# Differential attention: half of the value projection moved into the loop over heads, heads turned in the bank of their values, all rotations before the loop

### What does this kernel compute?

```python
def project(h, rotate):
    q, k, v = jnp.split(h @ w_in, 3, axis=-1)
    q = q.reshape(B, T, H, 2, d) * (d ** -0.5)      # H = 8, d = 64
    k = k.reshape(B, T, H, 2, d)
    if rotate:                                       # latent tokens only
        q, k = _apply_rope(q, cos, sin), _apply_rope(k, cos, sin)
    return q, k, v.reshape(B, T, H, 2 * d)
def attend(q, k, v):
    s = jnp.einsum('bqhjd,bshjd->bhjqs', q, k)
    p = jax.nn.softmax(s, axis=-1)
    a = p[:, :, 0] - lam_full * p[:, :, 1]
    o = jnp.einsum('bhqs,bshe->bqhe', a, v)
    return _rms(o) * subln_g * (1.0 - lam_init)
```

### What was edited?

The second pair of value chunks (heads 4 to 7) leaves `diff_v`. Its 64 groups of three matmuls are made in `diff_attn`, some at most steps from 1 to 29, behind the step's score and in bank 7 (`fill`, `FILL_STEPS`, four fills of 16 groups); ScalarE copies each full bank to `vd` (`filled`, at steps 4, 13, 21 and 29). Heads are therefore turned in the bank of their values (5 or 6), and written to a new tile `head_out` instead of `xh` and `xl`, which the fills still read. The values of head h wait until head h - 2 is written out of that bank. The weight splits that stood in `diff_v` move to steps 4, 15 and 32, their rests to steps 4, 16 and 33. The exchange of `qk` rows starts after each pair of `diff_qk`; six rotations come in `diff_qk`, ten in `diff_v`. Squares move ahead of `turn_out` in their step, and the mean, scale, turn and write-out of a head one step forward.

```diff
+AT_VALUES = (TURN_LAG + 3, TURN_LAG + 4)
+AT_SQUARE, AT_HI = TURN_LAG + 5, TURN_LAG + 9
+AT_MEAN, AT_SCALE, AT_LO = TURN_LAG + 5, TURN_LAG + 6, TURN_LAG + 9
+AT_TURN = TURN_LAG + 9
+FILL = 2 * DT
+FILL_STEPS = ((1, (4, 4, 4, 4)), (6, (2,) * 8), (15, (3, 2, 2, 2, 2, 2, 3)), (23, (3, 2, 2, 2, 2, 2, 3)))
+AT_FILLED = {4: 0, 13: 1, 21: 2, 29: 3}
+AT_SPLIT, AT_REST = {4: (-1, 1), 15: (0, 0), 32: (0, 1)}, {4: (-1, 1), 16: (0, 0), 33: (0, 1)}
+ROPES_AT = (6, 12, 2 * DH)
...
+            head_out = sb("head_out", [P, 2 * DH, TOK], F32R, where=g)
...
@@ POOL, diff_v
-                    for s in range(2):
-                        pool.wait_ge(evac[s], 2 * (ph["sa"], ph["sb"])[s])
                     for g in range(4):
+                        for s in range(2):
+                            pool.wait_ge(evac[s], 2 * ((ph["sa"], ph["sb"])[s] - 3 + g))
@@ ScalarE, diff_attn
+                    def filled(f):
+                        s, b = divmod(f, 2)
+                        tile_done((values["sa"], values["sb"])[s] + 1, s, b, 2 * (values["q"] + 1) + s)
+                        nc.scalar.copy(vd[:, 2 * b:2 * b + 2, (2 + s) * CW:(3 + s) * CW],
+                                       pt[:, SUM, :].rearrange("p (a c) -> p a c", a=2)).then_inc(evac[s], 1)
...
                     for v in range(V_STEPS):
+                        if AT_SQUARE <= v < AT_SQUARE + 4 * DH and (v - AT_SQUARE) % 4 == 0:
+                            square_o((v - AT_SQUARE) // 4)
                         if TURN_LAG <= v < V + TURN_LAG:
                             turn_out((v - TURN_LAG) // 2, (v - TURN_LAG) % 2)
+                        if v in AT_FILLED:
+                            filled(AT_FILLED[v])
                         if 0 < v < V:
                             exps(v // 2, v % 2)
+                        if v in AT_SPLIT:
+                            pair, s = AT_SPLIT[v]
+                            split(q0 + pair, s, late=late)
+                        if AT_HI <= v < AT_HI + 4 * DH and (v - AT_HI) % 4 == 0:
+                            hi_o((v - AT_HI) // 4)
@@ VectorE, diff_qk, diff_v
+                        if i == 3:
+                            dve.wait_ge(rope_landed, 16)
+                            for r in range(ROPES_AT[0]):
+                                rope(r)
                         rest(2 * (q0 + i + 1) + 1, 1)
...
+                    for r in range(ROPES_AT[0], ROPES_AT[1]):
+                        rope(r)
+                    rest(2 * (q0 + 1), 0, late=late)
+                    for r in range(ROPES_AT[1], ROPES_AT[2]):
+                        rope(r)
@@ VectorE, diff_attn
                     for v in range(V_STEPS):
+                        if AT_LO <= v < AT_LO + 4 * DH and (v - AT_LO) % 4 == 0:
+                            lo_o((v - AT_LO) // 4)
...
-                        if v == 4:
-                            rest(2 * q0 + 1, 1)
+                        if v in AT_REST:
+                            pair, s = AT_REST[v]
+                            rest(2 * (q0 + pair) + s, s, late=late)
@@ TensorE
             def turn_head(h):
                 pe.wait_ge(o_scaled, h + 1)
-                if h:
-                    pe.wait_ge(x_ready, head_x + h)
...
-                    ins = nc.tensor.transpose(pt[:, SUM, cut], tmp[:, 2 + h % 2, cut], ident)
+                    ins = nc.tensor.transpose(pt[:, 5 + h % 2, cut], tmp[:, 2 + h % 2, cut], ident)
...
+                    def fill(f, a, b):
+                        s, half = divmod(f, 2)
+                        if a == 0:
+                            if half == 0:
+                                pe.wait_ge(lo_ready, 2 * (2 * (before["q"] + 1) + s + 1))
+                            if f:
+                                was, t = divmod(f - 1, 2)
+                                pe.wait_ge(evac[was], 2 * ((before["sa"], before["sb"])[was] + 1) + t + 1)
+                        for i in range(a, b):
+                            n, k = 2 * half + i // DT, i % DT
+                            ins = value_products(pt[:, SUM, (n % 2) * CW:(n % 2 + 1) * CW], s, n, k)
...
                         if g == 0 and h >= 2:
-                            pe.wait_ge(o_scaled, h - 1)
+                            pe.wait_ge(x_ready, head_x + h - 1)
...
                     for v in range(V_STEPS):
                         if 0 < v < V:
                             score(v // 2, v % 2)
+                        fills(v)
                         if TURN_LAG <= v < V + TURN_LAG:
                             turn_probs((v - TURN_LAG) // 2, (v - TURN_LAG) % 2)
-                        if TURN_LAG + 2 <= v < V + TURN_LAG + 2 and (v - TURN_LAG) % 2 == 0:
-                            values((v - TURN_LAG) // 2 - 1)
+                        for g in range(2):
+                            if AT_VALUES[g] <= v < AT_VALUES[g] + 4 * DH and (v - AT_VALUES[g]) % 4 == 0:
+                                values(2 * ((v - AT_VALUES[g]) // 4) + g)
                         if AT_TURN <= v < AT_TURN + 4 * (DH - 2) and (v - AT_TURN) % 4 == 0:
                             turn_head((v - AT_TURN) // 4)
```

More of the change, by code:

```diff
@@ L213, in trunk @@
         with ExitStack() as g:
+            head_out = sb("head_out", [P, 2 * DH, TOK], F32R, where=g)
+        with ExitStack() as g:
             xn = sb("xn", [P, 2, TT, D], F32R, where=g)
@@ L764, in _ @@
                 elif kind == "diff_v":
-                    dst, count = vd, 2
                     act.wait_ge(lam_step, 2)
                     nc.scalar.activation(lam_e, lam2, ACT.Exp).then_inc(lam_exp, 1)
[L768 to L780, removed]
+                    for s in range(2):
+                        for b in range(2):
+                            tile_done(s0[s], s, b, 2 * q0 + s)
+                            nc.scalar.copy(vd[:, 2 * b:2 * b + 2, s * CW:(s + 1) * CW],
+                                           pt[:, 2 * s + b, :].rearrange("p (a c) -> p a c", a=2)).then_inc(evac[s], 1)
+                            if s == 1 and b == 0:
+                                exps(0, 0)
+                        if s == 0:
+                            split(q0 + 1, 0, late=late)
                 elif kind == "diff_attn":
@@ L1251, in _ @@
                 elif kind == "diff_v":
-                    count = 2
                     dve.wait_ge(lam_exp, 1)
@@ L1503, in score @@
                 nk, k0 = (TOK, 0) if g == 0 else (CTX, LAT)
+                if g == 0 and b == 0:
+                    pe.wait_ge(roped, DH + h + 1)
                 if u:
@@ L1750, in turn_probs, with fills @@
                         ins.then_inc(probs_turned, 1)
+                    before = ph["before"]
+                    def fill(f, a, b):
[9 more added lines that the diff above has]
+                            ins = value_products(pt[:, SUM, (n % 2) * CW:(n % 2 + 1) * CW], s, n, k)
+                        if b == FILL:
+                            ins.then_inc((first_tile_done[s], chunk_done)[half], 1)
+                    def fills(v):
+                        for f, (first, counts) in enumerate(FILL_STEPS):
+                            if first <= v < first + len(counts):
+                                a = sum(counts[:v - first])
+                                fill(f, a, a + counts[v - first])
                     def values(u):
@@ L1762, in values @@
                         ins.then_inc(pv_done, 1)
-                    for s in range(2):
-                        pe.wait_ge(evac[s], 2 * s0[s])
-                    pe.wait_ge(roped, 16)
+                    pe.wait_ge(evac[1], 2 * (before["sb"] + 1))
                     for v in range(V_STEPS):
```

82 lines of the change are left out of this document (33 added, 49 removed).

### Where does the old version spend its time?

How to read it: one execution, slowest core, us unless ns; L and a number is a source line. 1 busy time by engine, 2 the same in 40 slices (tenths; PEclk the granted TensorE clock), 3 DMA queues, 4 the chain that set the end, 5 groups by cost and what they waited for, 6 DMA issues and landing times.

```text
span 1881.5 us, 27442 instructions
## 1 busy us (share of the span) xinstructions
PE 1841.5 (98%) x9984; PEld 1580.3 (84%) x9984; DVE 1185.8 (63%) x1898; ACT 688.2 (37%) x1152; POOL 150.0 (8%) x228
## 2 busy tenths in 40 slices
PE   8999999999989999999999999999999999989997
PEld 6888888898976888888889888888898899978886
DVE  6877773355378478777423787763258655667764
ACT  4432232233358342232222332322235333545542
POOL 0010100100301201100000111100000000010000
PEclk9999999999999999999999999999999999989998
DMA  8465643335420146665333566642333222645553
GB/s 323 151 205 193 197 155 99 97 111 162 135 68 1 52 133 211 195 191 184 109 94 94 180 195 195 195 144 84 105 121 131 85 88 92 194 140 189 189 168 124
DMA packets 81886, 271.85 MB, mean 144 GB/s; under 512 B 9489, under 2 KB 14865, under 8 KB 81809
## 3 DMA queue, kind: packets, MB, share of 16 engines
q1 hardware_dynamic: 62354, 201.58, 32.6%
q0 software_dynamic: 19456, 69.22, 12.1%
HBM read 267.62 MB, written 1.05 MB: 143 GB/s over the span
## 4 chain that ended last, share of the span: by engine, by line
PE 91%; DVE 5%; issue 2%; ACT 2%; DMA 0%; POOL 0%; POOLq 0%; SPq 0%; DVEq 0%; ACTq 0%
PE pt L1435 20%; PE pt L1438 20%; PE pt L1436 20%; PE pt L1410 9%; PE pt L1409 4%; PE pt L1630 2%; PE pt L1845 2%; PE pt L1847 2%; PE pt L1846 2%; DVE wl L860 1%; PE pt L1634 1%; PE pt L1508 1%; PE pt L1729 1%; PE pt L1730 1%; PE pt L1731 1%
## 5 line engine op out<-in xcount | busy, mean ns | idle before, releaser
L860 DVE TENSOR_TENSOR wl<-raw,wh 128x1024 fp32r<-128x1024 f32 (+2 forms) x394 | 432.3, 1136 | 407.2 <-ACT wh L571 403.2
L1435 PE MATMUL pt<-xh,wh 128*128 128x512 f32 (+1 forms) x1312 | 494.4, 377 | 0.2 <-DVE wl L860 0.2
L1436 PE MATMUL pt<-xh,wl 128*128 128x512 f32 (+1 forms) x1312 | 493.5, 376 | 0.0
L1438 PE MATMUL pt<-xl,wh 128*128 128x512 f32 (+1 forms) x1312 | 492.2, 376 | 0.0
L571 ACT CAST wh<-raw 128x1024 fp32r<-128x1024 f32 (+2 forms) x394 | 364.0, 970 | 273.1 <-PE pt L1438 148.5
L872 DVE CUSTOM_DVE_ANT_0 pt<-modw,raw 128x1024 f32<-128x1024 f32 x256 | 305.8, 1256 | 10.1 <-DMA modw<-in_mod_rows 10.1
L1438 PEld LDWEIGHTS pt<-xl,wh 128*128 128x128 f32 x1312 | 246.9, 188 | 45.1
L1435 PEld LDWEIGHTS pt<-xh,wh 128*128 128x128 f32 x1312 | 246.9, 188 | 44.8 <-issue 0.4
L1436 PEld LDWEIGHTS pt<-xh,wl 128*128 128x128 f32 x1312 | 246.9, 188 | 44.7
L720 ACT CAST uh<-tmp 128x512 f32 (+3 forms) x88 | 49.8, 568 | 288.1 <-DVE tmp L1164 279.7
L1435 PE MATMUL pt<-uh,wh 128*128 128x512 f32 x396 | 154.0, 389 | 0.0
(11 more groups left out here) (222 smaller groups left out, 2771.9 us busy)
## 6 DMA issues: line engine op xcount, KB each, us to landing
raw<-in_ffn_w SPq DMA_DIRECT2D x238, 512.0 KB, 4.0
modw<-in_mod_rows POOLq DMA_DIRECT2D x128, 512.0 KB, 4.6
raw<-in_ret_w_in SPq DMA_DIRECT2D x48, 512.0 KB, 4.4
raw<-in_diff_w_in SPq DMA_DIRECT2D x24, 512.0 KB, 4.5
raw<-in_ffn_w SPq DMA_DIRECT2D x32, 256.0 KB, 3.9
raw<-in_ret_w_out SPq DMA_DIRECT2D x16, 512.0 KB, 4.2
region<-in_mod_rows SPq DMA_DIRECT2D x8, 512.0 KB, 13.9
region<-in_mod_start SPq DMA_DIRECT2D x8, 512.0 KB, 14.7
```

The lines of the kernel that those rows point to most:

```text
L860: nc.vector.tensor_tensor(flat(wl[:, s, cut]), raw[:, raw_slot(late, s, p), 0:part_rows * CW], flat(wh[:, s, cut].bitcast(F32)), ALU.subtr ...
L1435: nc.tensor.matmul(bank, w_hi[:, k, cut], hi(k), start=a, stop=False)
L1436: nc.tensor.matmul(bank, w_lo[:, k, cut], hi(k), start=False, stop=False)
L1438: return nc.tensor.matmul(bank, w_hi[:, k, cut], lo(k), start=False, stop=b)
```

### What were the times without the change?

| | |
|---|---|
| Time, median of 3 runs (lowest to highest) | 1882.33 us (1881.70 to 1883.78) |
| Profiled execution, its own time | 1883.57 us |
| Its span, first to last instruction | 1881.5 us |
| Mean granted TensorE clock | 0.994 |
| Busy share of PE, DVE, ACT, POOL | 98%, 63%, 37%, 8% |
| Chain that ended last, by engine | PE 91%, DVE 5%, issue 2%, ACT 2% |

### Faster or slower?

The edit hardly moved the run time (+0.17%).

| | before | after |
|---|---|---|
| Median of 20 executions each (lowest to highest) | 1882.72 us (1881.54 to 1884.82) | 1886.03 us (1883.43 to 1888.54) |
| Ratio after to before (95% interval) | | 1.0017 (1.0011 to 1.0023) |
| Profiled execution: span | 1881.5 us | 1884.9 us |
| Its mean granted TensorE clock | 0.994 | 0.991 |

The changed kernel is 3.3 us slower, 0.17%. The interval does not reach 1, so the loss is measured and not noise; it is inside the 0.2% that the prediction counted as no change, and inside its range, 1.9 us above its forecast.

The account below looks back on a forecast made before the run. Between projection and output projection, 63.2 of 77.9 us is matmul work, 14.7 waiting or slow clock. Walk gains 1.8, switches cost 2.5, a clock fall 1.1: 1.8 slower, 1884.1 us, range 1877.8 to 1888.3.

Parts of the forecast that it names:

- The walk: Waits followed step by step, without switches: first steps gain 3.0 us, loop 0, drain loses 1.25; a gain of 1.8.
- the clock: Full speed in the first steps, where 1.7 us was lost; one fall to half clock late in the drain, 1.1.
- The switches: Change of operand kind around 26 fill pieces: 0.09 us in, 0.10 back; 2.5 us slower, bounds 0 to 4.9.
- First steps: Projection to step 9: 23.60 us against 18.69, 7.92 of it fills; gain 3.0 despite waits at scores 6 and 7.
- Gain nothing: Loop, step 9 to 30: 61.3 us against 46.27 with 15.1 of fills; waits of 3.3, much as before.
- Rival A: Fills soak up every wait of the loop: gain 8.6 us, 1873.7; chance of more than 0.2% faster 0.17.
- a loop without brackets: Sign in the changed profile that the forecast is wrong and Rival A right: no waits in the loop.
- Drain: Step 30 to output projection: 14.2 us instead of 12.98, loss 1.25; waits of 1.2, 2.3, 0.6 and 0.3.
- rival B: Clock falls twice, also after step 5: 4.1 us slower, 1886.4, up to 1888; chance of more than 0.2% slower 0.20.
- the second window of half clock: Sign in the changed profile that the forecast is wrong and rival B right.
- Nothing gained: Turning heads in bank 5 or 6 removes a wait that showed no idle time: 0 us.
- Costs nothing: Moved rotations and row exchange, through before needed: the first exponentials at 515.8, before ScalarE's last copy at 517.4.

Follow-up runs that it names:

- experiment 3: Changed kernel plus 31 products nobody reads, 15 at steps 6 and 7 and 16 at step 34: 1884.54 us, 1.0006 of the kernel before.
- experiment 4: Changed kernel with each step's fills ahead of its score instead of behind it: 1882.62 us, 0.9999 of the kernel before.
- Experiment 1: Changed kernel with the last split moved from step 32 to 36, its rest from 33 to 39: 1883.37 us, 1.0001 of the kernel before.
- experiment 6: Changed kernel without fills, second pair of value chunks back in the projection, all else as changed: 1892.43 us, 1.0045 of the kernel before.
- experiment 9: Kernel before with only the exchange of rows by group and the early rotations: 1883.17 us, 1.0000 of the kernel before.
- experiments 6 to 8: experiment 6, and on it either squares behind exponentials and low write-out behind mixes (1897.31 us, 1.0081) or write-out one step later (1904.39 us, 1.0117).
- experiment 5: Changed kernel with fills ahead of scores, last split at step 36, bank copies behind their step's exponentials: 1882.62 us, 0.9994 of the kernel before.
- experiment 10: experiment 5 plus 12 products nobody reads ahead of the turn of step 6: 1883.71 us, 1.0000 of the kernel before.

### Why was the prediction right, and where it was off?

The forecast was 1.8 us slower, measured were 3.3. The walk held stage by stage; the clock did not. That the number came so near is in part luck, since two errors of opposite sign stand in the sum.

**What moved.** Projection and fills hold the same 192 matmuls at the same pace; the projection ended at 517.14 (forecast 517.3).

**The switches.** From the first to the second matmul of a fill 0.22 us pass, then 0.12 (560.94, 561.16, 561.28): 0.10 a piece, as taken from the earlier trace rows. The Trainium skill (TensorE: Matmul & The Clock Gate, Architectural detail) lets the queue pull weight loads ahead of running matmuls; at this change of kind the trace does not show it. The fill's first weight load starts at 560.94 with its own matmul, the second at 561.05, 0.11 ahead of its own.

**First steps.** The waits at scores 2 to 4 went, and those of score 6, turn and score 7 came: 0.87, 0.85 and 0.60 measured, 1.1, 1.0 and 1.1 forecast. The walk gave 23.60 without switches, and with those of seven pieces 24.6 at most; with the clock held they took 24.32 (experiment 3).

**Loop.** Scores 15 and 23 waited 1.07 each (forecast 1.2), score 11 waited 0.26 (0.55). "Gain nothing" was a loss of 1.05: 62.44 less 46.27 and 15.12 of fills. The switches of its 19 pieces would alone be 1.9 at 0.10, so the waits were smaller than walked. That fills behind a score cannot stand in its wait was shown by experiment 4 at scores 15 and 23. Rival A, a loop without brackets, is refuted. Its argument that mid-loop waits of before are under 0.2 us read one head only: its trace has 0.42 at 565.19 and at 583.15. Half of rival A's gain of 8.6 gives 1878.0, not 1878.5.

**Drain.** 1.07, 2.35, 0.55 for 1.2, 2.3, 0.6; 14.39 us with the clock held for a forecast of 14.2. The cause in the forecast was split and squares ahead of a copy-out. Experiment 1 shows it for the split: without it the wait is 0.72, where before had 0.77. For the squares it is not shown; they stayed where they were.

**The clock** is the mis-sized term. The forecast had one new fall worth 1.1 and none in the first steps, where before lost 1.7: 0.6 us less lost than before. In the profiled execution rival B took place, with the second window of half clock that the prediction named as a sign of being wrong: 6.8 and 3.4 us at half, together 4.1 by experiment 3, which is 2.4 more than before. Over all executions it is less, by the estimates above 1.4 to 2.1 more than before. With the clock held the stages took 125.42, 0.2 more than before, where the sum without falls was 0.7 more. So walk and switches were half a us too dear, and the falls 2 us or more too cheap. (The 125.26 of before hold one fall of 1.7; without it the 0.2 are the 1.9 of work and waits.)

**"Nothing gained" by the turned heads' bank** was true of gains only. That sentence looked for a wait that the bank removes and not for what the order that comes with it costs when no fill covers it: 8.8 us (experiment 6). "Costs nothing" held for the rotations (experiment 9). What stays open: the step of the values, the other step numbers and the bank are tied in experiments 6 to 8, so the 8.8 us are not divided between them; and how often each of the two falls comes in the changed kernel is not known, since mean clocks count other falls too.

### What carries over to other kernels?

Work moved into a stage with holes gains only at the holes it can stand in, and on an in-order queue it must be ahead of the waiting instruction (experiment 4: 3.4 us in the medians, 1.1 of it in the loop by the profile). Look at what comes along on the other engines: one weight split in the wrong step of the drain cost some 2.7 of the 3.3 us. A resource that is shared because other work covers the price should also be timed without that cover; a part of the change, put only where waits were long, then beat both kernels.

### What did the runs show of the hardware that was not expected?

- The same kernel on the same input had mean clocks from 0.991 to 0.994, with medians of 1887.7 to 1883.4 us; one profiled execution is a sample of that. Not all of the difference lies where the change is: the fall at 45 us stands in the profile of after and not in that of before.
- Waits of 0.87, 0.85 and 0.60 us with work between them were followed by 6.8 us at half clock in one execution, and the same waits to a quarter of a us (0.86, 0.85, 0.85) by 3.4 us in experiment 1. In experiment 5, with waits of 1.05 and 0.86 there, nothing fell in the first steps.
- Products that nobody reads held the clock at 1.00 where waits had stood (experiment 3), but gained nothing where the clock had not fallen (experiment 10).
